# Turning the hidden rows of a mixture-of-experts block on TensorE instead of through a DMA spread and VectorE, with one SyncE wait order for the expert weights

**Profiler page.** The page is one execution under the profiler, slowest core; times in us unless marked ns, Lnnn a source line. Parts: engine busy times, 40 slices in busy tenths (PEclk is TensorE's granted clock), DMA queues, the critical chain, the costliest instruction groups (busy, mean ns, idle before and its releaser), DMA issues. The chain is left out here.

```text
span 3004.1 us, 39548 instructions
## 1 busy us (share of the span) xinstructions
PE 2707.0 (90%) x12065; PEld 1646.2 (55%) x12066; DVE 1564.4 (52%) x2999; ACT 972.5 (32%) x2178; POOL 564.7 (19%) x827
## 2 busy tenths in 40 slices
PE   8999999999999957889977999589999999999960
PEld 6677777777777644555564555334444444444420
DVE  2556556555656567888843555433333343333327
ACT  2333333333333325777734656100000000000008
POOL 2111111111111111222210111222222222222210
PEclk9999999999999968999988999799999999999985
DMA  6000010001000070000042222198777679696848
GB/s 239 32 32 25 24 38 35 24 24 38 31 28 25 21 236 15 12 8 8 8 142 85 91 84 84 50 382 309 270 277 277 213 247 320 224 318 232 282 170 301
DMA packets 204144, 395.19 MB, mean 132 GB/s; under 512 B 26643, under 2 KB 66835, under 8 KB 201889
## 3 DMA queue, kind: packets, MB, share of 16 engines
q1 hardware_dynamic: 152800, 333.75, 31.0%
q0 software_dynamic: 16704, 48.61, 4.5%
q10 hardware_dynamic: 34560, 11.84, 1.7%
HBM read 311.25 MB, written 71.08 MB: 127 GB/s over the span
## 5 line engine op out<-in xcount | busy, mean ns | idle before, releaser
L659 PE MATMUL z_psum<-w_in_sb,hT 128*128 128x512 f32 x1088 | 480.5, 593 | 0.0
L653 PE MATMUL z_psum<-hT,w_in_sb 128*128 128x128 f32 x3264 | 374.1, 276 | 0.8 <-ACT hT L329 0.8
L653 PEld LDWEIGHTS z_psum<-hT,w_in_sb 128*128 128x128 f32 x3264 | 369.9, 193 | 1.7 <-ACT hT L329 1.2
L1904 PE MATMUL gate_psum<-w_gate_sb,block_rows_T 128*128 x720 | 318.8, 596 | 19.7 <-DVE block_rows_T L1843 16.0
L1919 PE MATMUL down_psum<-w_down_sb,hidden_T 128*128 x720 | 319.1, 597 | 14.5 <-DVE hidden_T L1859 14.5
L659 PEld LDWEIGHTS z_psum<-w_in_sb,hT 128*128 128x128 f32 x1088 | 200.8, 191 | 220.7 <-issue 220.7
L1908 PE MATMUL up_psum<-w_up_sb,block_rows_T 128*128 x720 | 316.4, 593 | 0.0
L1817 ACT COPY block_out<-down_psum 128x512 f32<-128x512 f32 x45 | 26.3, 585 | 815.4 <-issue 804.8
L1614 PE MATMUL y_psum<-w_out_sb,mix_T 128*128 128x512 f32 x544 | 243.4, 601 | 0.9 <-DVE mix_T L1467 0.9
L1904 PEld LDWEIGHTS gate_psum<-w_gate_sb,block_rows_T 128*128 128x128 f32 x720 | 137.7, 192 | 193.3 <-issue 193.2
L1919 PEld LDWEIGHTS down_psum<-w_down_sb,hidden_T 128*128 128x128 f32 x720 | 137.2, 191 | 190.1 <-issue 190.1
(11 more groups left out here) (309 smaller groups left out, 3487.5 us busy)
## 6 DMA issues: line engine op xcount, KB each, us to landing
w_gate_sb<-in_w_e_gate SPq DMA_DIRECT2D x32, 2048.0 KB, 11.3
w_up_sb<-in_w_e_up SPq DMA_DIRECT2D x32, 2048.0 KB, 10.7
w_down_sb<-in_w_e_down SPq DMA_DIRECT2D x32, 2048.0 KB, 12.7
expert_rows<-scratch_moe SPq DMA_DIRECT2D x17, 1024.0 KB, 8.6
w_in_sb<-in_w_in SPq DMA_DIRECT2D x7, 2048.0 KB, 18.7
hidden_by_lane<-hidden ACTq DMA_DIRECT2D x720, 16.0 KB
scratch_z<-z_ring SPq DMA_DIRECT2D x34, 256.0 KB, 2.1
scratch_h<-h SPq DMA_DIRECT2D x17, 512.0 KB, 2.6
```

The source lines that it names most:

```text
L653: mm = pe.matmul(out[:, hd * P:(hd + 1) * P], w[:, c, col:col + P], hT[:, u, c, :], start=(c == 0), stop=(c == DC - 1))
L659: mm = pe.matmul(out[:, :], hT[:, u, c, :], w[:, c, g * HW:(g + 1) * HW], start=(c == 0), stop=(c == DC - 1))
L1904: mm = pe.matmul(gps[:, :], xT[:, u, c, :], part(wg, slot, c), start=(c == 0), stop=(c == DC - 1))
```

**Old kernel.**

- time, median of 3: 3002.68 us (3001.67 to 3005.86)
- the profiled execution's own time: 3005.86 us
- its span in the profile: 3004.1 us
- mean granted clock of TensorE: 0.958
- TensorE matmul busy: 2707.0 us, 90%
- down product (L1919) waiting for hidden_T: 14.5 us
- VectorE, ScalarE, GpSimd busy: 52%, 32%, 19%
- DMA, mean over the span: 132 GB/s

**Task.**

```python
D_MODEL, N_EXPERTS, TOP_K, D_EXPERT, ROW_BLOCK = 1024, 32, 2, 512, 128

def grouped_experts(t, experts, gates, wg, wu, wd):
    # rows sorted by expert, each expert's rows padded to blocks of 128
    ...
    def run(args):
        xb, e = args                       # xb: 128 rows of 1024, e: their expert
        return (jax.nn.silu(xb @ wg[e]) * (xb @ wu[e])) @ wd[e]
    ys = lax.map(run, (xs, blk_exp)).reshape(R, t.shape[1])
    ...
```

**Modification.** The hidden rows are no longer spread by DMA and transposed by VectorE. TensorE transposes the four 128x128 squares of a block against the identity into a PSUM tile, after the down product of the block before, and ScalarE copies the tile to hidden_T. The down weights keep their plain order of rows, since no lanes have to be matched. SyncE's loads are regrouped too: gate and up of a run are issued together once up of the run that held the slot is done, down of the run before follows, and then SyncE itself waits for the arrivals (down of run r-1, then gate and up of run r) and passes each on through a semaphore that counts runs, on which TensorE waits. The blocks' run numbers are kept unscaled for that. Before, TensorE waited on the DMAs' own semaphores, and each load was issued when its own slot was free and the load of the same matrix before it had landed.

```diff
--- before.py
+++ after.py
@@ -1583,7 +1583,7 @@
             cp(keep["run_expert"][:, :], lps[0:1, 0:P])
 
             cp(keep["run_before"][:, 1:P], lps[0:1, P:2 * P - 1])
-            ts(keep["block_run"][:, :], lps[0:1, 2 * P:3 * P], 16.0, None, ALU.mult)
+            cp(keep["block_run"][:, :], lps[0:1, 2 * P:3 * P])
             cp(keep["block_slot"][:, :], lps[0:1, 3 * P:4 * P])
 
             dve.wait_ge(blk_in, 16)
@@ -1686,24 +1686,24 @@
         xT = sb("block_rows_T", [P, 2, DC, P])
         sg = sb("silu_gate", [P, D_EXP])
         a = sb("hidden", [P, D_EXP])
-        ar = sb("hidden_by_lane", [P, LANES, P])
         aT = sb("hidden_T", [P, 2, FC, P])
         out = sb("block_out", [P, 2, D])
         gps, ups = ps("gate_psum", [P, D_EXP]), ps("up_psum", [P, D_EXP])
+        aps = ps("hidden_T_psum", [P, HW])
         dps = ps("down_psum", [P, 2, HW])
         g_in, u_in, d_in = (sem(f"w_{n}_loaded") for n in ("gate", "up", "down"))
 
+        g_run, u_run, d_run = (sem(f"w_{n}_of_run") for n in ("gate", "up", "down"))
         slot_ok, x_in, o_out = sem("slots_ready"), [sem(f"rows_gathered{u}") for u in range(2)], sem("rows_scattered")
         tok_ok, xT_ok = sem("tokens_ready"), sem("rows_T_ready")
         g_ps, u_ps, eg_ok, a_ok = sem("gate_in_psum"), sem("up_in_psum"), sem("gate_exp_ready"), sem("hidden_ready")
-        ar_in, aT_ok, d_ps, d_act, d_dve = (sem("hidden_spread"), sem("hidden_T_ready"), sem("down_in_psum"),
-                                            sem("out_half0"), sem("out_half1"))
+        a_ps, aT_ok, d_ps, d_act, d_dve = (sem("hidden_T_in_psum"), sem("hidden_T_ready"), sem("down_in_psum"),
+                                           sem("out_half0"), sem("out_half1"))
         step_ = sem("p5_dve_step")
 
         stand, sp_stand = sem("p5_pool_stand"), sem("p5_sync_stand")
         block = ctx.enter_context(nc.Block())
         MAXT = (N_BLOCKS - 1) // 2
-        ARRIVED = 16 * LANES * LANES
 
         def load(eng, src, lo, hi):
             return eng.value_load(src, min_val=lo, max_val=hi)
@@ -1715,7 +1715,7 @@
             wuv = dr["w_e_up"].rearrange("l e (c p) f -> (l e) p c f", p=P)
             wdv = dr["w_e_down"].rearrange("l e (c p) d -> (l e) p c d", p=P)
 
-            def fetch(r, done, v, w, arrived):
+            def fetch(r, done, parts):
 
 
                 entry = lambda name, lo, hi: load(sp, keep[name][0:1, bass.ds(r, 1)], lo, hi)
@@ -1723,33 +1723,36 @@
                 if not isinstance(r, int) or r > 0:
                     sp.wait_ge(done, entry("run_before", 1, N_BLOCKS))
                     sp.sem_inc(sp_stand, 1)
-                wait(sp, arrived, r * 16)
-                sp.sem_inc(sp_stand, 1)
-                sp.dma_start(w[:, bass.ds(slot, 1), :, :].rearrange("p o c n -> p (o c) n"),
-                             v[bass.ds(e, 1)].rearrange("o p c n -> (o p) c n")).then_inc(arrived, 16)
-
-            def gate(r):
-                fetch(r, g_ps, wgv, wg, g_in)
-
-            def up(r):
-                fetch(r, u_ps, wuv, wu, u_in)
+                for v, w, arrived in parts:
+                    sp.dma_start(w[:, bass.ds(slot, 1), :, :].rearrange("p o c n -> p (o c) n"),
+                                 v[bass.ds(e, 1)].rearrange("o p c n -> (o p) c n")).then_inc(arrived, 16)
+
+            def gate_up(r):
+                fetch(r, u_ps, ((wgv, wg, g_in), (wuv, wu, u_in)))
 
             def down(r):
-                fetch(r, d_ps, wdv, wd, d_in)
+                fetch(r, d_ps, ((wdv, wd, d_in),))
+
+            def arrived(r, *pairs):
+                for loaded, of_run in pairs:
+                    sp.wait_ge(loaded, r * 16 + 16)
+                    sp.sem_inc(of_run, 1)
+
 
             last = load(sp, keep["last_run"][0:1, 0:1], 1, N_EXP - 1)
-            gate(0)
-            up(0)
+            gate_up(0)
             down(0)
-            gate(1)
-            up(1)
+            arrived(0, (g_in, g_run), (u_in, u_run))
+            gate_up(1)
+            arrived(0, (d_in, d_run))
+            arrived(1, (g_in, g_run), (u_in, u_run))
             with sp.Fori(2, last + 1) as r:
-                gate(r)
-                up(r)
+                gate_up(r)
                 down(r - 1)
+                arrived(r - 1, (d_in, d_run))
+                arrived(r, (g_in, g_run), (u_in, u_run))
             down(last)
-            sp.wait_ge(d_in, last * 16 + 16)
-            sp.sem_inc(sp_stand, 1)
+            arrived(last, (d_in, d_run))
 
         @block.gpsimd
         def _(pool):
@@ -1799,17 +1802,14 @@
             n = load(act, trips[0:1, 0:1], 1, MAXT)
 
             def gate(b):
-                act.wait_ge(g_ps, b + 2)
+                act.wait_ge(g_ps, b + 1)
 
                 wait(act, a_ok, b)
                 nc.scalar.activation(sg[:, :], gps[:, :], ACT.Exp, scale=-1.0).then_inc(eg_ok, 1)
 
-            def spread_a(b):
-                act.wait_ge(a_ok, b + 1)
-                wait(act, aT_ok, b)
-                for i in range(LANES):
-                    for j in range(LANES):
-                        act.dma_start(ar[j * SQ:(j + 1) * SQ, i, :], a[i * SQ:(i + 1) * SQ, j * P:(j + 1) * P]).then_inc(ar_in, 16)
+            def copy_a(b, u):
+                act.wait_ge(a_ps, b + 1)
+                nc.scalar.copy(aT[:, u, :, :].rearrange("p c t -> p (c t)"), aps[:, :]).then_inc(aT_ok, 1)
 
             def copy_out(b, u):
                 act.wait_ge(d_ps, b + 2)
@@ -1818,11 +1818,11 @@
 
             def blk(b, u):
                 gate(b)
-                spread_a(b)
                 copy_out(b - 1, 1 - u)
+                copy_a(b, u)
 
             gate(0)
-            spread_a(0)
+            copy_a(0, 0)
             blk(1, 1)
             blk(2, 0)
             with act.Fori(1, n) as i:
@@ -1850,14 +1850,8 @@
                 chain.after(tt(sg[:, :], gps[:, :], sg[:, :], ALU.mult))
                 dve.wait_ge(u_ps, b + 2)
 
-                wait(dve, ar_in, b * ARRIVED)
+                wait(dve, a_ps, b)
                 tt(a[:, :], ups[:, :], sg[:, :], ALU.mult).then_inc(a_ok, 1)
-
-            def turn_a(b, u):
-                dve.wait_ge(ar_in, b * ARRIVED + ARRIVED)
-                wait(dve, d_ps, b)
-                nc.vector.transpose(aT[:, u, :, :].rearrange("p c (i r) -> p c i r", r=SQ),
-                                    ar[:, :, :].rearrange("p i (c s) -> p c i s", s=SQ)).then_inc(aT_ok, 1)
 
             def copy_out(b, u):
                 dve.wait_ge(d_ps, b + 2)
@@ -1868,12 +1862,10 @@
                 hidden(b)
                 turn_x(b + 1, 1 - u)
                 copy_out(b - 1, 1 - u)
-                turn_a(b, u)
 
             turn_x(0, 0)
             turn_x(1, 1)
             hidden(0)
-            turn_a(0, 0)
             blk(1, 1)
             blk(2, 0)
             with dve.Fori(1, n) as i:
@@ -1888,7 +1880,7 @@
 
             def run_of(b):
 
-                return (load(pe, keep["block_run"][0:1, bass.ds(b, 1)], 16, 16 * N_EXP),
+                return (load(pe, keep["block_run"][0:1, bass.ds(b, 1)], 1, N_EXP),
                         load(pe, keep["block_slot"][0:1, bass.ds(b, 1)], 0, 1))
 
             def part(w, slot, c, cols=slice(None)):
@@ -1899,19 +1891,26 @@
                 pe.wait_ge(xT_ok, b + 1)
 
                 wait(pe, a_ok, b)
-                pe.wait_ge(g_in, run)
+                pe.wait_ge(g_run, run)
                 for c in range(DC):
                     mm = pe.matmul(gps[:, :], xT[:, u, c, :], part(wg, slot, c), start=(c == 0), stop=(c == DC - 1))
                 mm.then_inc(g_ps, 1)
-                pe.wait_ge(u_in, run)
+                pe.wait_ge(u_run, run)
                 for c in range(DC):
                     mm = pe.matmul(ups[:, :], xT[:, u, c, :], part(wu, slot, c), start=(c == 0), stop=(c == DC - 1))
                 mm.then_inc(u_ps, 1)
 
+            def turn_a(b, u):
+                pe.wait_ge(a_ok, b + 1)
+                wait(pe, aT_ok, b)
+                for c in range(FC):
+                    mm = pe.transpose(aps[:, c * P:(c + 1) * P], a[:, c * P:(c + 1) * P], ident[:, :])
+                mm.then_inc(a_ps, 1)
+
             def down(b, u):
                 run, slot = run_of(b)
                 pe.wait_ge(aT_ok, b + 1)
-                pe.wait_ge(d_in, run)
+                pe.wait_ge(d_run, run)
                 wait(pe, d_act, b)
                 wait(pe, d_dve, b)
                 for half in range(2):
@@ -1924,12 +1923,13 @@
                 gate_up(b, u)
 
                 down(b - 1, 1 - u)
-
-
-            pe.sem_inc(g_ps, 1)
+                turn_a(b, u)
+
+
             pe.sem_inc(u_ps, 1)
             pe.sem_inc(d_ps, 1)
             gate_up(0, 0)
+            turn_a(0, 0)
             blk(1, 1)
             blk(2, 0)
             with pe.Fori(1, n) as i:
@@ -2067,9 +2067,8 @@
     arrays, dr = {}, {}
     for name in _INS:
         a = _np.ascontiguousarray(inputs[name])
-        if name in ("w_e_gate", "w_e_up", "w_e_down"):
```

(4 more changed lines are left out.)

**Estimate beforehand.** The prediction took TensorE to set the pace in the expert stage, a block taking 20.6 us. Its terms, 19.7 - 7.3 - 7.6 + 7.5 = +12.3 us, led to 3015 us, range 3004 to 3025.

**Effect.** New time over old: 1.0115, so slower.

| | before | after |
|---|---|---|
| median | 3004.27 us (4 runs) | 3037.96 us (4 runs) |
| ratio after / before | | 1.0115, 95% interval 1.0101 to 1.013 |
| span of the profiled execution | 3004.1 us | 3032.7 us |
| expert stage, start of the first gate to SyncE's load of final_row | 958.9 us | 988.7 us |

The kernel is slower by 1.15%. The expert stage, 1956.66 to 2915.55 us before and 1955.37 to 2944.07 us after, grew by 29.8 us; the rest of the span moved by about 1 us. The two profiled executions took 3005.86 and 3034.39 us, 28.5 us apart, where the medians are 33.7 us apart; what follows is read from these two.

The account below looks back on a forecast made before the run.

Parts of the forecast that it names:

- the length of a burst: SyncE's weight loads in the expert stage: later bursts of 20 us fit a block of 21.0 us, barely, without further waits.
- one wait, near 2002 us: Early in the expert stage, weights announced near 2003.5 us: TensorE waits about 6 us before gate, perhaps 2 us more for a lowered clock.
- The reading behind the 20 us: Two up loads before, at 1982.65 and 2032.40, bound 18 MB of weights: 16.6 us per 6.29 MB with queues kept full.
- bursts longer than a block: Case in the expert stage where weight bursts take longer than a block: the kernel takes 3025 us.
- The transposes' price: Four transposes per block in TensorE's full row take 0.44 us; 45 blocks add 19.7 us.
- What the move gives back: Expert stage: early waits for hidden_T vanish, 7.3 us; the last down starts sooner and runs unslowed, 7.6 us.

**Why the prediction was wrong.**

The forecast was 3015 us, range 3004 to 3025; the kernel took 3037.96 us, where the kernel before took 3004.27. Its direction was right and its size was not. A run here is the stretch of one to several blocks of 128 rows that belong to one expert, and a burst is the three loads that SyncE issues together: gate and up of a run, and down of the run before.

**The main cause.** SyncE announces gate and up of a run only after down of the run before, issued behind them, has landed. With that order taken back, the transposes kept on TensorE, the kernel took 3008.75 us (3007.27 for the kernel before on the same chip) and the expert stage was 27.7 us shorter; with only the two waits exchanged, so that gate and up are announced first, it took 3011.98 us. The kernel before with nothing but the new load order took 3048.63 us. The price has two parts in the trace of the changed kernel: gate waits 20.4 us in six waits where with the old order it waits 2.0 us in one, and the gate matmuls behind four of the waits run 1.5, 3.2, 1.8 and 1.8 us longer than 7.03 us, together 8.2 us. 18.4 + 8.2 = 26.6 of the 27.7 us.

**The step that failed: the length of a burst.** The forecast saw the mechanism and priced one wait, near 2002 us, at about 6 us plus 2 us of lowered clock, 7.5 us in its sum. That one came nearly as forecast: the burst issued at 1982.78 us was announced 19.3 us later, gate began at 2002.10 us after 5.41 us of idleness, and its matmuls took 8.53 instead of 7.03 us. The forecast then took every later burst as 20 us, shorter than a block of 21.0 us, and concluded that no wait would follow. From issue to issue the next bursts took 22.2, 22.0 and 25.6 us, and later 24.9 us (2088.35 to 2113.22 us) and 25.3 us: down lands 21.9 us after gate's issue, and about 3 us more pass before the next issue. So in that later stretch each run of a single block puts the announcement about 4 us further behind TensorE (24.9 - 21.04). With the landing put 3 us ahead of the next issue, an estimate from these rows, the announcements of three such runs come near 2110.3, 2135.5 and 2161.3 us, and TensorE was ready for the gates at 2116.2, 2137.3 and 2158.4 us: 6 us ahead, 2 us ahead, 3 us late. Gate waited again at 2049.97, 2161.37, 2587.18 and 2905.94 us.

What the 20 us left out was the pause. Moving the bytes took about 21 us of the 24.9, close to the 20 us forecast for the whole burst. But SyncE waits for every arrival before it issues again, and between bursts the DMA engines moved nothing for four slices of 1 us; that time had to be added. The Trainium skill, in "DMA: Bandwidth & Descriptors", section "Anatomy of one DMA — SWDGE (gpsimd) path", gives a DMA a fixed part of about 2 us beside its bytes, mostly completion; it says so of DMAs issued by GpSimd, and these are SyncE's. The empty slices of this trace are longer than that, with SyncE's own turn-round in them, and no run here separates the two.

The reading behind the 20 us was wrong too. The forecast took two up loads of the kernel before, at 1982.65 and 2032.40 us, to bound the 18 MB of three runs, 16.6 us a run. They bound only the up loads. Of all that SyncE's queue carried in that window the profile of the kernel before has 17.21 MB, where three runs are 18.87 MB (millions of bytes, 6.29 to a run):

```profile
DMA packets 9568, 19.01 MB, mean 382 GB/s; under 512 B 864, under 2 KB 2159, under 8 KB 9566
...
q1 hardware_dynamic: 7263, 17.21, 93.5%
```

That is 18.2 us for the 6.29 MB of a run (49.75 x 6.29 / 17.21), and 19.2 us at 382 GB/s with the 1.05 MB of rows that a block moves. So even with the queues kept full the margin to a block of 21.0 us was about 2 us, not the 4 us that 16.6 us suggest.

The forecast did name bursts longer than a block as a possibility, and put it at 3025 us. It came about and cost more: by the trace the waits and the slower matmuls come to 26.6 us, where 3025 us leaves room for 17.5 (the 7.5 us of the sum and 10 more). The four later waits of 2.9 to 4.1 us and the 6.8 us of slower matmuls behind them were sized too low there.

**The slack was also missed.** In this kernel a burst of 25 us costs little if gate and up are announced as they land, because 32 runs have 45 blocks, 29.6 us of blocks to a run on average (45 x 21.04 / 32). Gate lands 8.5 us after its issue, down 21.9 us after gate's issue, and TensorE does gate and up of a block ahead of down of the block before, so gate is needed first. The kernel with the two waits exchanged shows it: its bursts follow each other after 24.7 and 25.2 us in a stretch of different experts, and it has one wait of 2.1 us for gate and one of 1.7 us before down.

**The transposes' price was right.** Four were forecast at 0.44 us a block, 19.7 us in all. The changed kernel has 0.44 us from the first transpose to the next gate, and making them twice, with the old load order, cost 20.2 us by the medians and 19.0 us in the stage. The profile's duration of a transpose is not this price. The Trainium skill, in "TensorE: Matmul & The Clock Gate", Part 4, names about 275 ns for a 128x128 bf16 transpose in one kernel. The trace has nearly that duration for these of float32 (273 ns, the mean of the 180 of the hidden rows), but the next one starts after 0.11 us, so four cost 0.44 and not 1.1 us.

**What the move gives back was right in size, and slightly low.** The forecast had 7.3 us of early waits of the down product for the turned hidden rows, and 7.6 us at the end of the stage, where the last down would start sooner and run at the full clock. The waits for the turned rows fell from 14.5 to 0.9 us, and the last down started 8.4 us after the one before it (14.2 before) and took 7.13 us (9.07 before): 7.8 us at the end. With the old load order the kernel's stage is 2.1 us above before, where the forecast's terms give 19.7 - 14.9 = 4.8 us; 1.7 us of the difference is a shorter wait for the first weights of the second run, 2.0 us after 3.7, which the forecast did not count.

So moving the turning to TensorE is close to neutral by itself, 1.0015 of the time before, and 27.7 of the 29.8 us by which the stage grew are the load order's.

**What to carry to other kernels.**

When one engine waits for transfers on behalf of another, it must announce them in the order in which the consumer needs them; a wait for the transfer that lands last, placed first, delays all others. For a loader that waits for its whole burst before it issues the next, take the cycle from issue to issue, with the idle slices of the DMA engines in it, and compare that with the consumer's cycle; a rate read from back-to-back loads is too short. Take such a rate from the bytes that moved in the window, not from two issues of one of several loads. A cycle longer by 4 us than the consumer's is not seen in the first block: it accumulates over runs without reuse, so count the consecutive ones.

**What the runs showed of the hardware.**

A wait of TensorE of about 3 to 5 us was often followed by slower matmuls: after 4.13 us of idleness sixteen took 10.19 instead of 7.03 us, and the granted clock in that stretch was 0.74, against 1.00 in undisturbed ones. Here is the window from 2049 to 2062 us of the changed kernel (us; busy us and instructions of PE, PEld, DVE, ACT, POOL; clock, DMA share, GB/s):

```profile
2049.00:2062.00 13.00, 12.03 (x21) 5.21 (x22) 1.14 (x2) 0.60 (x1) 4.02 (x5) 0.74 0.81 279
```

0.74 is the mean of a part at the lower of the two levels, 1.2 GHz, and a part at 2.4 GHz. The length of the idleness alone does not set the price: after 5.41 us the loss was 1.5 us, after 3.08 us (at 2587.18 us) only 0.1 us. The losses were about 40% of the waits' own sum here (8.2 of 20.4 us), so the waits of TensorE cost about 1.4 times their idle time.
